# A decoder step: probabilities scaled on GpSimd, key blocks in pairs, h2 transposed by VectorE

**Trace summary.** How to read it: one execution, slowest core, us unless ns; L and a number is a source line. 1 busy time by engine, 2 the same in 40 slices (tenths; PEclk the granted TensorE clock), 3 DMA queues, 4 the chain that set the end, 5 groups by cost and what they waited for, 6 DMA issues and landing times. The chain is left out here.

```text
span 1113.5 us, 14796 instructions
## 1 busy us (share of the span) xinstructions
PE 1027.6 (92%) x4727; PEld 463.4 (42%) x4727; DVE 656.8 (59%) x1369; ACT 396.4 (36%) x932; POOL 191.2 (17%) x269
## 2 busy tenths in 40 slices
PE   4899989999999999888999999998799999999954
PEld 2464433344454545554444444444333333333321
DVE  2600699999899999848667153336244353535345
ACT  5421763640487542566777231222000000000013
POOL 0302000000000003330000010003534334343042
PEclk9999999999999999789999999997899999999978
DMA  9704516530500022536000022118769698579357
GB/s 338 255 5 102 227 38 261 174 139 0 108 7 1 1 71 87 166 129 140 1 1 25 1 100 76 57 47 316 285 226 361 242 361 351 198 265 343 128 184 321
DMA packets 73717, 170.83 MB, mean 153 GB/s; under 512 B 27719, under 2 KB 44215, under 8 KB 63273
## 3 DMA queue, kind: packets, MB, share of 16 engines
q1 hardware_dynamic: 57996, 122.80, 31.2%
q0 software_dynamic: 15648, 47.13, 12.2%
HBM read 237.20 MB, written 23.91 MB: 235 GB/s over the span
## 5 line engine op out<-in xcount | busy, mean ns | idle before, releaser
L1510 PE MATMUL psum<-mem 128*64 128x512 f32 x768 | 174.2, 607 | 11.2 <-DVE mem L2609 7.0
L1017 PE MATMUL psum<-mem 128*128 128x512 f32 (+1 forms) x384 | 147.8, 541 | 1.4 <-DVE mem L2062 0.8
L1037 PE MATMUL psum<-mem 128*128 128x512 f32 x320 | 140.7, 595 | 0.0
L1406 PE MATMUL psum<-mem 128*128 128x512 f32 x256 | 113.1, 595 | 0.7 <-issue 0.7
L883 POOL DMA_INDIRECT mem<-h_rows,ids_i x96 | 92.4, 963 | 67.4 <-DVE mem L2609 32.2
L1510 PEld LDWEIGHTS psum<-mem 128*64 128x64 f32 x768 | 54.6, 140 | 113.3 <-issue 103.0
L1017 PEld LDWEIGHTS psum<-mem 128*128 128x128 f32 x384 | 71.6, 190 | 69.0 <-issue 58.8
L1037 PEld LDWEIGHTS psum<-mem 128*128 128x128 f32 x320 | 59.9, 190 | 77.6 <-issue 76.3
L1534 PE MATMUL psum<-mem 128*64 128x512 f32 x384 | 86.6, 592 | 2.4 <-DVE mem L2600 2.4
L2158 DVE TENSOR_SCALAR_CACHE_REDUCE marks<-mem,top_try_low 128x384 uint16<-128x384 uint16 (+2 forms) x96 | 84.5, 942 | 0.6
L2158 DVE TENSOR_SCALAR_CACHE_REDUCE marks<-mem,top_try 128x384 bf16<-128x384 bf16 (+2 forms) x90 | 79.2, 942 | 0.5
(11 more groups left out here) (411 smaller groups left out, 1384.4 us busy)
## 6 DMA issues: line engine op xcount, KB each, us to landing
mem<-in_w_exp_gate SPq DMA_DIRECT2D x48, 1024.0 KB
mem<-in_w_exp_up SPq DMA_DIRECT2D x48, 1024.0 KB
mem<-in_w_exp_down SPq DMA_DIRECT2D x48, 1024.0 KB
mem<-in_w_ada SPq DMA_DIRECT2D x24, 1024.0 KB, 14.9
y_of_slot<-mem POOLq DMA_DIRECT2D x24, 512.0 KB, 4.2
mem<-in_x_prompt SPq DMA_DIRECT2D x16, 512.0 KB, 4.6
mem<-in_w_in SPq DMA_DIRECT2D x3, 2048.0 KB, 7.6
h_rows<-mem POOLq DMA_DIRECT2D x8, 512.0 KB, 2.9
```

The lines of the kernel that those rows point to most:

```text
L1017: mm = pe.matmul(bank[0:rows(i), 0:width], h_t[:, k, cols(i)], w[:, k, 0:width], start=(k == 0), stop=(k == KT - 1))
L1037: mm = pe.matmul(bank[:, 0:n_t], w[:, k, c0:c0 + P], h_t[:, k, t0:t0 + n_t], start=(k == 0), stop=(k == KT - 1))
L1406: mm = pe.matmul(psum[0:r, 2 * (p % 2) + c, :], mix_t[:, k, cols(i)], w_out[:, k, c * 512:(c + 1) * 512], start=(k == 0), stop=(k == KT - 1))
L1510: mm = pe.matmul(psum[half_rows(half), 2 + u, :].rearrange("p (n f) -> p n f", n=2), x_slot_t[:, u, k, half_rows(half)], gate_up_w[2 * u + ...
```

**Old kernel.**

| what | value |
|---|---|
| median of 3 runs | 1114.64 us |
| the profiled execution, its own time | 1115.17 us |
| its span in the trace | 1113.5 us |
| TensorE busy | 1027.6 us, 92% |
| VectorE busy | 656.8 us, 59% |
| ScalarE busy | 396.4 us, 36% |
| GpSimd busy | 191.2 us, 17% |
| mean granted TensorE clock | 0.966 |
| a tile of h2 (512 KB) written by GpSimd, issue to landing | 2.9 us |
| an x tile of 512 KB by SyncE, issue to landing | 4.6 us |

**Task.**

```python
def layer_forward(x, c, ...):
    sh_a, sc_a, g_a, sh_m, sc_m, g_m = ada_modulation(c, w_ada, b_ada)
    h = modulate(rms_norm(x, norm1_g), sh_a, sc_a)
    gq, gk, gv, glog, gr, dq, dk, dv, iq, ik, iw = project_heads(h, w_in, ...)
    gla_state, go = gla_scan(gla_state0, gq, gk, gv, glog, gla_chunk_len)
    mix = concat([gla_output(go, gr, ...), dsa_fn(dq, dk, dv, iq, ik, iw)])
    x = x + g_a * (mix @ w_out)
    h2 = modulate(rms_norm(x, norm2_g), sh_m, sc_m)
    x = x + g_m * hmoe(h2, ...)          # group top 1 of 4, expert top 2 of 4

# dsa_prompt, one block of 128 queries:
sc = indexer_scores(iq_b, iw_b, ik)      # iq: 4 index heads of 64
sc = where(kpos <= pos_b, sc, -inf)
_, idx = top_k(sc, 256)                  # a query below 256 selects all its keys
s = einsum(q, k_sel) * 64 ** -0.5        # 8 heads, 2 key heads
p = softmax(where(valid, s, -inf))
o = einsum(p, v_sel)
```

**Modification.**

- The index query product of tokens 0 to 511 takes tokens 256 to 511 alone.
- In the prompt attention VectorE takes only the inverse of the sum; GpSimd multiplies the probabilities by it. GpSimd's loads of modulation rows are issued between these.
- `turn` runs for two key blocks, then scores, then `weigh` for the two blocks before. The transposed probabilities have four buffers, not three.
- Seven of nine tiles of h2 are no longer transposed by TensorE. SyncE reads them back from memory spread over four partition quadrants, and VectorE transposes them in blocks of 32; their routing weights are loaded in another row order.
- The first expert step's rows come by one indirect transfer with indices copied straight from PSUM, and are transposed by TensorE and copied by ScalarE. The weight loads of step 1 wait for these rows; before, they waited for the indices.

```diff
+def token_chunk(kind, c):
...
+    return (TOPK, 512 - TOPK) if kind == "iq" and c == 0 else TOKEN_CHUNKS[c]
...
         prob = [at(G + 4224, GQ, GROUP_BLOCKS * P), at(KS + 3360, GQ, GROUP_BLOCKS * P)]
-        prob_t = at(G + 8832, 3, 512)
+        prob_t = [at(G + 8832 + 512 * n, 512) for n in range(3)] + [at(mask_at[NT], 512)]
+        TURN_BANKS = (4, 5)
         w_route = at(G + 10432, KT, QUAD)
...
         OUT_ORDER = (0, NT, *range(1, NT))
+        DVE_TURNED = (0, *range(2, TILES - 1))
+        PE_TURNED = (1, TILES - 1)
...
             sp.dma_start(b_route[:, N_GROUPS:20], a["b_route_expert"].to_broadcast([P, NE])).then_inc(s_w_route_loaded, 16)
+            def load_h2_spread(p):
...
+                n = DVE_TURNED.index(p)
+                i = OUT_ORDER[p]
+                sp.wait_ge(s_h2d[p % 2], 16 * (p // 2 + 1))
+                if n >= 2:
+                    sp.wait_ge(s_h2_t_dve, ADA_LATE + n - 1)
+                for q in range(P // QUAD):
+                    sp.dma_start(h2_spread[q * QUAD:(q + 1) * QUAD, n % 2, :, :],
+                                 h2_dram[i * P:(i + 1) * P, q * 256:(q + 1) * 256].rearrange("(q t) c -> t q c", t=QUAD)).then_inc(s_h2_spread[n % 2], 16)
...
                 sp.dma_start(x_again[0:rows(i), p % 2, :], x_dram(i)).then_inc(s_x[p % 2], 16)
+                if p == 1:
+                    sp.wait_ge(s_row_min, len(units))
+                    of_rows_pk = lambda name: a[name][0].rearrange("(p k) c -> p k c", k=KT)
+                    sp.dma_start(w_route_pk[:, :, 0:N_GROUPS], of_rows_pk("w_route_group")).then_inc(s_w_route_pk, 16)
+                    sp.dma_start(w_route_pk[:, :, N_GROUPS:20], of_rows_pk("w_route_expert")).then_inc(s_w_route_pk, 16)
+                if p - 2 in DVE_TURNED:
+                    load_h2_spread(p - 2)
+            load_h2_spread(TILES - 2)
...
-            sp.wait_ge(s_ids_known, 1)
+            sp.wait_ge(s_xs[0], 16)
             fetch_gate_up(1)
...
             pool.wait_ge(s_states_out, 64)
-            pool.wait_ge(s_v_pages_used, 2)
-            rep_rows(gate_a, 2, s_rep2_loaded)
-            rep_rows(shift2, 3, s_rep2_loaded)
-            rep_rows(gain2, 4, s_rep2_loaded)
-            pool.dma_start(norm2, a["norm2_g"].to_broadcast([P, D])).then_inc(s_rep2_loaded, 16)
+            def normalise(u):
...
+                pool.wait_ge(s_inv, u + 1)
+                x = unit_of(u)[3]
+                pool.tensor_scalar(x, x, a_inv[:, u:u + 1], None, ALU.mult).then_inc(s_prob, 1)
...
+            for u in range(len(units)):
+                normalise(u)
+                if u == PER_GROUP - 1:
+                    pool.wait_ge(s_v_pages_used, 2)
+                    rep_rows(gate_a, 2, s_rep2_loaded)
+                if u == 2 * PER_GROUP - 1:
+                    rep_rows(shift2, 3, s_rep2_loaded)
+                if u == 3 * PER_GROUP - 1:
+                    rep_rows(gain2, 4, s_rep2_loaded)
+                    pool.dma_start(norm2, a["norm2_g"].to_broadcast([P, D])).then_inc(s_rep2_loaded, 16)
...
-            gather_x(0)
+            pool.indirect_dma_start(x_rows_first, None, h2_dram, bass.IndirectOffsetOnAxis(ids_first[:, :], axis=0)).then_inc(s_xs[0], 16)
+            pool.wait_ge(s_ids_known, 2)
             gather_x(1)
...
                 if j + GATHERED_BEFORE < STEPS:
-                    pool.wait_ge(s_x_slot_t, j + 1)
+                    if j == 0:
+                        pool.wait_ge(s_first_turned, 1)
+                    else:
+                        pool.wait_ge(s_x_slot_t, j)
                     gather_x(j + GATHERED_BEFORE)
...
                 k, slot, b = turns[m]
-                if m >= 2:
-                    pe.wait_ge(s_turn_kept, m - 1)
+                if m >= len(TURN_BANKS):
+                    pe.wait_ge(s_turn_kept, m - len(TURN_BANKS) + 1)
                 if b == 0:
...
                     x = unit_of(PER_GROUP * k + GQ * slot + 2 * (q % 2) + q // 2)[3]
-                    t = pe.transpose(psum[:, 4 + m % 2, q * P:(q + 1) * P], x[:, b * P:(b + 1) * P], ident)
+                    t = pe.transpose(psum[:, TURN_BANKS[m % len(TURN_BANKS)], q * P:(q + 1) * P], x[:, b * P:(b + 1) * P], ident)
                 t.then_inc(s_turned, 1)
...
                 for n in range(2):
-                    mm = pe.matmul(psum[kv(n), 6 + slot, 0:2 * P], dkv[:, b, P + n * HD:P + (n + 1) * HD], prob_t[:, m % 3, 2 * n * P:2 * (n + 1) * P],
+                    mm = pe.matmul(psum[kv(n), 6 + slot, 0:2 * P], dkv[:, b, P + n * HD:P + (n + 1) * HD],
+                                   prob_t[m % len(prob_t)][:, 2 * n * P:2 * (n + 1) * P],
                                    start=(b == 0), stop=(b == groups[k][0][slot]))
...
-            for m, (k, slot, b) in enumerate(turns):
-                step = m % GROUP_BLOCKS
-                turn(m)
-                if m == OUT_PART_AT:
-                    out_products()
-                if step < PER_GROUP and step % 2 == 0 and k + 1 < len(groups):
-                    score_pair(PER_GROUP * (k + 1) + step)
-                if m >= 1:
-                    weigh(m - 1)
+            for first in range(0, len(turns), 2):
+                turn(first)
+                turn(first + 1)
+                for m in (first, first + 1):
+                    k, step = turns[m][0], m % GROUP_BLOCKS
+                    if m == OUT_PART_AT:
+                        out_products()
+                    if step < PER_GROUP and step % 2 == 0 and k + 1 < len(groups):
+                        score_pair(PER_GROUP * (k + 1) + step)
+                if first >= 2:
+                    weigh(first - 2)
+                    weigh(first - 1)
+            weigh(len(turns) - 2)
             weigh(len(turns) - 1)
...
                     pe.wait_ge(s_logit_parts_kept, p - 1)
+                if p == 0:
+                    pe.wait_ge(s_w_route_pk, ADA_LATE + 32)
+                if p in DVE_TURNED:
+                    pe.wait_ge(s_h2_t_dve, ADA_LATE + DVE_TURNED.index(p) + 1)
                 for k in range(KT):
-                    if k % 4 == 0:
-                        pe.wait_ge(s_h2_t, 2 * p + k // 4 + 1)
+                    if p in PE_TURNED and k % 4 == 0:
+                        pe.wait_ge(s_h2_t, 2 * PE_TURNED.index(p) + k // 4 + 1)
                     g = slice(QUAD * (k % 4), QUAD * (k % 4) + QUAD)
-                    mm = pe.matmul(psum[g, 6, (p % 2) * P:(p % 2) * P + r], w_route[:, k, :], h2_t[:, p % 2, k, 0:r], start=(k < 4), stop=(k >= 4))
+                    mm = pe.matmul(psum[g, 6, (p % 2) * P:(p % 2) * P + r], (w_route if p in PE_TURNED else w_route_pk)[:, k, :], h2_t[:, p % 2, k, 0:r], start=(k < 4), stop=(k >= 4))
                 mm.then_inc(s_logit_parts, 1)
...
                 u = j % 2
-                pe.wait_ge(s_x_slot_t, j + 1)
+                if j == 0:
+                    pe.wait_ge(s_first_x_t, 1)
+                else:
+                    pe.wait_ge(s_x_slot_t, j)
                 pe.wait_ge(s_ew[u], 64 * (j // 2 + 1))
...
-            keep_clock(7)
+            keep_clock(4)
+            pe.wait_ge(s_xs[0], 16)
+            for k in range(KT):
+                t = pe.transpose(psum[:, k // 4, (k % 4) * P:(k % 4 + 1) * P], x_rows_first[:, k:D:KT], ident)
+            t.then_inc(s_first_turned, 1)
             for j in range(STEPS):
...
                 act.wait_ge(s_turned, m + 1)
-                if m >= 3:
-                    act.wait_ge(s_weighed, m - 2)
-                act.activation(prob_t[:, m % 3, :], psum[:, 4 + m % 2, :], copy).then_inc(s_turn_kept, 1)
+                if m >= len(prob_t):
+                    act.wait_ge(s_weighed, m - len(prob_t) + 1)
+                act.activation(prob_t[m % len(prob_t)], psum[:, TURN_BANKS[m % len(TURN_BANKS)], :], copy).then_inc(s_turn_kept, 1)
...
             act.activation(col9[:, 2, :], col9[:, 2, :], ACT.Exp).then_inc(s_act_steps, 1)
+            act.wait_ge(s_ids_turned, 1)
+            act.activation(ids_first[:, :], psum[:, 2, 0:1], copy).then_inc(s_ids_known, 1)
             act.wait_ge(s_ids_turned, 2)
...
                            bias=K("quadrant_no")).then_inc(s_ids_known, 1)
+            act.wait_ge(s_first_turned, 1)
+            act.activation(x_slot_t[:, 0, :, :].rearrange("p (c k) t -> p c (k t)", c=2), psum[:, 0:2, :], copy).then_inc(s_first_x_t, 1)
...
-            def normalise(u):
+            def invert_sum(u):
...
                 dve.wait_ge(s_exp, u + 1)
-                own.wait(own.did(dve.reciprocal(a_inv[:, u:u + 1], a_sum[:, i, head:head + 1])))
-                dve.tensor_scalar(x, x, a_inv[:, u:u + 1], None, ALU.mult).then_inc(s_prob, 1)
+                dve.reciprocal(a_inv[:, u:u + 1], a_sum[:, i, head:head + 1]).then_inc(s_inv, 1)
...
             own.did(dve.memset(logit[:, NT, :], 0.0))
+            own.did(dve.memset(w_route_pk[:, :, 20:QUAD], 0.0))
             own.did(dve.memset(is_new_i[:, :, 0:2], 1))
...
+            def turn_h2(p):
...
```

(47 more changed lines are left out.)

**Estimate beforehand.** TensorE was taken to carry nearly all of the four changed stages, each priced as its time or a wait it shows. Gains of 6 + 5 + 4 + 4 + 5 = 24 us gave 1091 us, between 1079 and 1106.

**After the run.** Change in run time: +0.44%.

The changed kernel takes 1119.8 us, the median of 7 runs (1117.74 to 1121.93), against 1114.37 us before in the same comparison: a ratio of 1.0044, 95% interval 1.0024 to 1.0064. The forecast was 1091, a gain of 24 us. The profiled span went from 1113.5 to 1118.1 us.

What follows compares the result with a forecast made beforehand.

Steps and rivals of the forecast that it cites:

- shorter index products: Index queries: 16 products halved, 7 us of TensorE time, and VectorE's top-k search starts earlier; counted as 6 us.
- h2 transposed by VectorE: Routing: seven tiles skip TensorE's eight transposes, 7.6 us saved; 3 taken back for the trip through memory; 4 net.
- one first gather: First expert step: TensorE's 7.0 us wait shrinks with one indirect transfer in place of four; counted as 5 us.
- VectorE's relief: Attention scores: without the scaling VectorE reaches its row minima sooner; 4 of about 6 us of TensorE waits saved.
- the case against it: Attention: slow GpSimd scaling makes turns wait 2 to 4 us per group, clock falls, ending near 1125; slower: 0.05.
- The pairs: Attention: pairing halves turn/weigh switches for 72 blocks, 0.05 to 0.1 us a block, 4 to 7; counted as 5 us.

**Why the prediction was wrong.**

The forecast was a gain of 24 us, and the kernel became 5.4 us slower. Its three terms outside the attention (shorter index products, h2 transposed by VectorE, one first gather) held or did better; the failure lies in the attention and the wait ahead of its first turn.

**The main cause is the rate at which GpSimd scales the probabilities.** It takes 2.89 us for a 128x1024 unit where VectorE took 0.76, and 111.0 us for all 64 units. TensorE waits 27.6 us for it at seven first turns. With the scaling put back on VectorE and all else as changed, the kernel took 1098.8 us instead of 1119.8 (in two comparisons, whose kernel before took 1115.3 and 1114.4). With GpSimd scaling only 128 columns of each unit and nobody the others, at the same hand-over and in the same order, it took 1087.2 us, and the stretches from the first score to the first output product were 32.9 us shorter. So neither the additional engine in the chain nor the loads in its queue are the cost.

**The step that failed** is the one that treated the scaling as hidden once it was off VectorE. The prediction counted 4 us for VectorE's relief and nothing for GpSimd's time, and put a GpSimd several times slower than 0.8 ns a column into the case against it, with a chance of 0.05 of a slower kernel. That case is what happened: 2.8 ns a column at 1024 columns, waits of 0.9 to 9.2 us at seven first turns, 3.5 us a group on average where that case had 2 to 4, and TensorE's granted clock at 0.93 over the attention, where it had been 0.99. Of what that case also named, VectorE was not slowed by GpSimd, and late h2 tiles cost one wait of 0.6 us. No row of the profile before has a scaling on GpSimd, which was a reason to bound it from what there was: its cast of 128x128 took 0.75 us, as much as VectorE's scaling of 1024 columns (0.76).

```profile
L864 POOL CAST mem<-const 128x128 f16<-128x128 f32 x1 | 0.7, 747 | 143.0 <-DVE mem L2468 143.0
```

**A mean rate would have misled as well.** A group has 4,608 columns, about 14 us of GpSimd's time (111.0 / 8), and the attention had about 16 us for a group (130.05 / 8), so on average it fits. But a group starts with four units of the long tile, up to 4 x 2.89 = 11.6 us in a row, which its first turn waits for; the scores of the next group stand behind that turn in TensorE's order, so VectorE's row minima come late (it waits 76.8 us for scores in the attention, where it waited 32.7), GpSimd idles 30.1 us for VectorE's inverse sums, and the delay returns with the next group. VectorE did the same four in 3.0 us. The start shows the four in a row alone: first score to first turn, 12.9 us before, 19.4 after, and 11.9 when GpSimd scales 128 columns of each unit.

The two engines did not slow each other measurably: VectorE's row minimum of 1024 columns took 1220 ns before and 1219 after, and GpSimd's scaling of 1024 columns took 2.87 us each for the first four, with VectorE idle in the last 6 of 11.5 us, against 2.89 on average. The Trainium skill, page "SBUF — State Buffer", section "Who interferes with whom", has no contention with GpSimd for a VectorE instruction with at most one SBUF input outside its two-port modes; the row minimum reads PSUM and SBUF, and the trace agrees. The Trainium skill, page "GPSIMD Engine Reference", section "Key points", puts VectorE at about 2 times GpSimd's speed for elementwise work; at 1024 columns the traces have 2889 against 757 ns, 3.8 times, and the measurement decides.

**The pairs (two blocks turned, then two weighed): expected 5 us, got none.** The saving in TensorE's own time was there and larger than counted: two blocks take 2.04 instead of 2.34 us, 0.15 a block where 0.05 to 0.1 was counted, and TensorE's busy time in the attention fell by 9.2 us. What failed is that this was taken for time saved. But with VectorE scaling, the kernel with pairs took 1098.8 us and without them 1096.6, which the noise does not separate. What TensorE saved it waited: 4.9 us more for VectorE's row minima and 4.8 more for ScalarE's copies. By the order of the program both turns of a pair want a free PSUM bank of the same two, and ScalarE, with exponents in its queue, empties them one at a time; no run gave the pairs more banks, so this reason is read from the program and not shown. Next to GpSimd's slow scaling the pairs even cost: without them the kernel took 1114.2 us, with them 1119.8, in two comparisons whose kernel before took 1115.3 and 1114.4, and here the intervals of the ratios are apart (up to 1.0005 and from 1.0024).

**VectorE's relief: expected 4 us, and it is there in the waits.** TensorE's waits for row minima in the attention were 5.9 us before and 2.8 in the changed kernel. With pairs, the attention took 132.0 us when VectorE scaled and 120.7 when it did not and GpSimd's part was short. The waits for row minima fell from 10.8 to 3.0 us; the granted clock rose from 0.97 to 1.00, which is part of the gain. No kernel here has that with all the scaling done.

**The rest held.** The shortened index product, counted at 6 us, brought the first index score 7.9 us earlier, and 6.3 to 7.5 in the four other kernels that have it; the products themselves fell by 6.9 us (140.7 to 126.8 and 7.2). The h2 tiles transposed by VectorE, counted at 4 net, gave 4.7: TensorE's period per tile fell from 15.56 to 14.73 us, and the round trip through memory arrived in time, but for 0.6 us at the first tile. The first gather, counted at 5, gave 6.4 up to the first expert product. The second expert step then waits 4.1 us for weights, whose loads the change starts later, and the third starts 28.7 us after the first instead of 24.8; later waits happened to be shorter (15.9 to 14.0 us for the last gathered rows, among others), and the expert steps end 0.8 us shorter, which is within what they vary by among the other kernels here (323.6 to 329.2). Together that is 19.8 us (the long stretch between index scores and attention, 364.4 to 368.0 us over the traces with no order in it, is left out), and the kernel with these parts alone, VectorE scaling and blocks one by one, was 18.6 us faster than the kernel before.

**What to carry to other kernels.**

Before work moves to an engine because it is idle, price it on that engine, from a row or with one run, and compare not the sum with the stage but the longest run of it that a consumer waits for. A saving on an engine that shares its pace with two others shows first in the waits: here 9.2 us off TensorE's busy time gave nothing, as its waits for VectorE and ScalarE grew by 9.7. When a change bundles several parts, read the stretches between markers that both traces have; three of five parts here were worth 19 us and one took them all back.

**What was not expected of the hardware.**

GpSimd's float32 scaling by one value per partition takes 628 ns for 128 columns and 2889 for 1024, 2.5 ns a column, where VectorE takes 0.52 ((757 - 354) / 768, from 256 to 1024 columns). It is that slow with VectorE idle too: the first four long units of the attention took 2.87 us each (483.47 to 494.93 us), and VectorE did nothing in the last 6 us of them.
